# Thirty-two conditioning blocks moved to VectorE in the first projection, and entering states read into token rows in the state-space scan

## The chip, the cores and the metric

One core of one Trainium2 chip runs the whole kernel. The metric is the device time in microseconds (us) of one execution, smaller is better. The engines are named as the profile names them: PE (matrix multiply, PEld its weight loads), DVE (VectorE), ACT (ScalarE), POOL (GpSimd) and SP, which here only issues transfers.

## The reference

Two layers over 384 tokens (128 prompt tokens and 256 sample tokens) of width 1024. Each layer is a mixer (layer 0 a bidirectional state-space scan, "SSD", layer 1 a gated delta rule) and a convolutional feed-forward. What the change touches is the conditioning and the scan of layer 0:

```
ada = silu(cond) @ w_ada[i] + b_ada[i]          # i = 0, 1; 6 * 1024 columns each, for two conditions
sh_m, sc_m, gt_m, sh_f, sc_f, gt_f = split(ada, 6)
h = x * (1 + sc_m) + sh_m
proj = h @ w_in                                  # first projection: 49 blocks of 128 columns
# scan, per chunk c of 128 tokens, group g of 4 heads, per direction
y_inter = einsum('bcign,bcgrpn,bcigr->bcigrp', cc, s_prev, exp(acum))
y = y_intra + y_inter
...
```

`y_inter` is what the state that enters a chunk gives to its tokens: C times the state, scaled by the decay exp(acum) of each token and head.

## The kernel before

Every large product is split in three for precision: a weight block of 128 output columns is loaded by SP into one of four `raw` buffers, ACT rounds it to `whi` (L320), POOL forms the remainder `wlo` (L332), and PE multiplies `whi` with `hhi` and `hlo` and `wlo` with `hhi`, 24 matmuls of 128x384 to a block (L1144 to L1146). Each engine has its own program, written out in order; semaphores join them. An engine that waits holds back everything behind it in its program.

**The conditioning** is 96 blocks of `w_ada` (128 output columns each, 512 KB). 16 of them are done at the very start. The other 80, the phase `ada_rest`, are done by PE inside the scan, in the places `conditioning(g, lo, hi)`: `ada_block` (L402) multiplies the two columns of `scond` (silu of the two conditions) into a block with 8 plain fp32 matmuls whose outputs are 32 partitions high and collect in bank 3. `ADA_G` says how many blocks belong to each of the 8 groups. After the last block of a group ACT copies bank 3 to `arow` (`ada_rows`, L525), PE folds and turns it (`ada_columns`, L409), and DVE adds the bias (`ada_bias`, L413).

**The first projection** (`sin_pe`, `sin_act`, `sin_dve`) has steps s = 4 to 48, one block each. Up to s = 32, the result of a step passes through a three-tap convolution: ACT writes the centre tap (L1023), DVE adds two neighbours (L1087, L1092, four instructions), ACT applies silu (L1028). Between them the rates of the scan (`dt`) are worked out in small pieces, at fixed steps. Block s can be split into `whi` only once block s - 2 has left PE.

**The scan** (`ssd_pe`, `ssd_act`, `ssd_dve`, `ssd_pool`) goes over 8 groups g of four heads, each with three chunks u = 3g, 3g + 1, 3g + 2 (the prompt, and the two halves of the sample). In PE's program a group is: `segment(u+1)` (L1440, L1441, sums of log decays), `columns(g-1)`, `states(g)` (L1451), conditioning, `entry_decays(g,0)` (L1464), `outputs(u)` (L1489), conditioning, `turn_rows(u+3)` (L1430, L1431), `segment(u+2)`, `entry_decays(g,1)`, conditioning, `entry(g,0)` (L1476), `turn_rows(u+4)`, conditioning, `outputs(u+1)`, `segment(u+3)`, `turn_rows(u+5)`, `entry(g,1)`, conditioning, `outputs(u+2)`. Around it:

- ACT: `decays` (L1278, exp of a segment), `rows_lo` (L1311, eight copies that the next segment needs), `token_rows` (L1274, writes `xtok`), `gates_out` (writes `yhi`).
- DVE: `decayed` (L1569, `ge_s`, needs `decays`), `gates_lo` (L1611, two instructions, `ylo` from `proj` and `yhi`), `entered` (L1587 to L1590, turns the entering state's part into `y_in`), `gated_out` (L1598 to L1606), `new_state`, `masked` (L1561).
- POOL: `decay_rows` (L1355, `seg_hi`), `x_dt` (L1385), `state_weights` (L1366, `xw`), `state_decay`, `square_sums`.

DVE's order in a group is written out: `decayed(u+1)`, `conditioned`, `new_state`, `gated_out(u)`, `masked(u+3)`, `decayed(u+2)`, `gates_lo(g-1)` (from group 1 on), `entered(g,0)`, `masked(u+4)`, `gated_out(u+1)`, `decayed(u+3)`, `entered(g,1)`, `masked(u+5)`, `gated_out(u+2)`.

## Time and profile before

| | before |
|---|---|
| median of 3 runs | 1602.67 us (1597.7 to 1603.6) |
| profiled execution: time, span | 1600.62 us, 1598.7 us |
| PE busy | 1528.4 us, 96% of the span |
| PE weight loads | 1452.6 us, 91% |
| DVE, ACT, POOL busy | 872.5, 799.5, 905.3 us (55%, 50%, 57%) |
| share of the chain that ended last | PE 70%, issue 10%, DVE 9%, POOL 6%, ACT 4%, DMA 2% |
| mean granted TensorE clock | 0.974 of full speed |

The span runs from the first to the last instruction; the time has some 2 us more around it. Busy times of different engines overlap. A PE that is busy 96% of the time can only be helped by taking work from it, and only where nothing else then holds it back; so the two stretches that the change touches have to be read one by one.

### The profile page before, as it was taken

The numbers are of one execution on the slowest core, as the hardware profiler recorded it, in microseconds if no ns is written. First come the engines' busy times: TensorE is split into PE (matmuls) and PEld (weight loads), VectorE is DVE, ScalarE is ACT, GpSimd is POOL, SyncE is SP. The second block draws the span as 40 slices with busy tenths as digits, with TensorE's granted clock in tenths as the row PEclk, the third lists the DMA queues.
The fourth block names the chain that finished last, engine by engine and source line by source line (L and its number), as shares of the span: only waits on it lengthen the run. The fifth ranks groups of instructions, "written<-read, shape, count | busy, mean of one in ns | idle before, by whom it ended". The sixth has DMA issues, their size and how long they took to land.

```text
span 1598.7 us, 30956 instructions
## 1 busy us (share of the span) xinstructions
PE 1528.4 (96%) x11737; PEld 1452.6 (91%) x11737; DVE 872.5 (55%) x1814; ACT 799.5 (50%) x1461; POOL 905.3 (57%) x516
## 2 busy tenths in 40 slices
PE   8999999999999999999899999999889999999996
PEld 6999997887989999999899989778778989999996
DVE  3443105776447777613663449598873357777323
ACT  3655436776336544424766563656554345444332
POOL 2555556676563555657146556787763725555552
PEclk9999999999999999999999999999979999999998
DMA  9443437887351443434125323102123423444431
GB/s 376 122 124 114 131 121 269 307 297 279 122 151 56 129 130 120 147 123 152 53 80 173 96 92 104 41 28 54 41 81 119 148 77 106 131 120 139 140 114 40
DMA packets 58018, 209.65 MB, mean 131 GB/s; under 512 B 6320, under 2 KB 6448, under 8 KB 57648
## 3 DMA queue, kind: packets, MB, share of 16 engines
q1 hardware_dynamic: 56752, 205.96, 39.4%
q10 hardware_dynamic: 1152, 2.10, 0.4%
q8 instruction: 80, 1.31, 0.3%
q14 instruction: 34, 0.28, 0.1%
HBM read 200.63 MB, written 7.41 MB: 130 GB/s over the span
## 4 chain that ended last, share of the span: by engine, by line
PE 70%; issue 10%; DVE 9%; POOL 6%; ACT 4%; DMA 2%; POOLq 0%; SPq 0%; DVEq 0%; ACTq 0%
PE ps L900 6%; PE ps L902 6%; PE ps L901 6%; PE ps L808 6%; PE ps L810 6%; PE ps L809 6%; POOL wlo L332 4%; PE ps L1144 3%; PE ps L2884 3%; PE ps L1145 3%; PE ps L1146 3%; PE ps L2885 3%; PE ps L2886 3%; PE ps L402 2%; DVE ps L2457 2%
## 5 line engine op out<-in xcount | busy, mean ns | idle before, releaser
L332 POOL TENSOR_TENSOR wlo<-raw,whi 128x1024 fp32r<-128x1024 f32 (+1 forms) x191 | 484.3, 2536 | 416.0 <-ACT whi L320 415.7
L320 ACT ACTIVATE whi<-raw 128x1024 fp32r<-128x1024 f32 (+1 forms) x237 | 261.4, 1103 | 501.0 <-PE ps L810 186.9
L900 PE MATMUL ps<-hhi,whi 128*128 128x384 f32 x656 | 219.8, 335 | 2.5 <-POOL wlo L332 2.0
L974 DVE SCALAR_TENSOR_TENSOR evac<-ps,vec,evac 128x189 f32<-128x189 f32 (+3 forms) x440 | 166.5, 412 | 99.4 <-ACT evac L915 69.7
L902 PE MATMUL ps<-hhi,wlo 128*128 128x384 f32 x656 | 219.2, 334 | 0.0
L901 PE MATMUL ps<-hlo,whi 128*128 128x384 f32 x656 | 219.1, 334 | 0.0
L2649 POOL TENSOR_TENSOR wlo<-raw,whi 128x1024 fp32r<-128x1024 f32 x46 | 111.2, 2417 | 124.9 <-ACT whi L320 124.9
L2884 PE MATMUL ps<-hhi,whi 128*128 128x384 f32 x368 | 126.3, 343 | 1.7 <-POOL wlo L2649 1.7
L900 PEld LDWEIGHTS ps<-hhi,whi 128*128 128x128 f32 x656 | 123.1, 188 | 4.4 <-issue 3.2
L868 DVE SCALAR_TENSOR_TENSOR xr<-ps,ada,xr 128x128 f32<-128x128 f32 x64 | 23.8, 413 | 183.3 <-PE ps L810 183.2
L2886 PE MATMUL ps<-hhi,wlo 128*128 128x384 f32 x368 | 123.4, 335 | 0.0
L2885 PE MATMUL ps<-hlo,whi 128*128 128x384 f32 x368 | 123.4, 335 | 0.0
L901 PEld LDWEIGHTS ps<-hlo,whi 128*128 128x128 f32 x656 | 123.2, 188 | 0.0
L902 PEld LDWEIGHTS ps<-hhi,wlo 128*128 128x128 f32 x656 | 123.1, 188 | 0.0
L1144 PE MATMUL ps<-hhi,whi 128*128 128x384 f32 x360 | 120.5, 335 | 0.6 <-POOL wlo L332 0.6
L1146 PE MATMUL ps<-hhi,wlo 128*128 128x384 f32 x360 | 120.3, 334 | 0.0
L1145 PE MATMUL ps<-hlo,whi 128*128 128x384 f32 x360 | 120.3, 334 | 0.0
L808 PE MATMUL ps<-ghi,whi 128*128 128x384 f32 x352 | 118.6, 337 | 1.3 <-POOL wlo L332 1.3
L810 PE MATMUL ps<-ghi,wlo 128*128 128x384 f32 x352 | 117.6, 334 | 0.0
L809 PE MATMUL ps<-glo,whi 128*128 128x384 f32 x352 | 117.6, 334 | 0.0
L808 PE MATMUL ps<-yhi,whi 128*128 128x384 f32 x256 | 87.7, 343 | 2.5 <-POOL wlo L332 2.5
L809 PE MATMUL ps<-ylo,whi 128*128 128x384 f32 x256 | 86.1, 336 | 0.0
(375 smaller groups left out, 3574.2 us busy)
## 6 DMA issues: line engine op xcount, KB each, us to landing
raw<-w_in_in SPq DMA_DIRECT2D x98, 512.0 KB, 3.6
raw<-w_up_in SPq DMA_DIRECT2D x88, 512.0 KB, 3.5
raw<-w_ada_in SPq DMA_DIRECT2D x80, 512.0 KB, 4.4
raw<-w_down_in SPq DMA_DIRECT2D x32, 704.0 KB, 4.0
raw<-w_out_in SPq DMA_DIRECT2D x32, 512.0 KB, 3.6
first_ada<-w_ada_in SPq DMA_DIRECT2D x16, 512.0 KB, 10.1
qe<-e_keep SPq DMA_DIRECT2D x8, 512.0 KB, 6.7
s<-s_ssd_in SPq DMA_DIRECT2D x8, 256.0 KB, 4.0
```

The costliest lines, as they stand in the source:

```text
L320: act.activation(whi[:, z.mod(SPL), 0:p.kt * P], raw[:, b.mod(RAW), 0:p.kt * P], ACT.Copy).then_inc(hi_ready, 1)
L332: pool.tensor_tensor(wlo[:, z.mod(SPL), 0:p.kt * P], raw[:, b.mod(RAW), 0:p.kt * P], whi[:, z.mod(SPL), 0:p.kt * P].bitcast(F32), ALU.subt ...
L808: pe.matmul(out, a, rhi[:, h, :], start=(r == 0), stop=False)
L809: pe.matmul(out, a, rlo[:, l, :], start=False, stop=False)
L810: mm = pe.matmul(out, b, rhi[:, h, :], start=False, stop=(r == 2 * p.kt - 1))
L900: pe.matmul(out, a, hhi[:, k, :], start=(k == 0), stop=False)
L901: pe.matmul(out, a, hlo[:, k, :], start=False, stop=False)
L902: mm = pe.matmul(out, b, hhi[:, k, :], start=False, stop=(k == DT - 1))
L1144: pe.matmul(out, a, hhi[:, k, :], start=(k == 0), stop=False)
L2884: pe.matmul(out, a, hhi[:, k, :], start=(k == 0), stop=False)
L2885: pe.matmul(out, a, hlo[:, k, :], start=False, stop=False)
L2886: mm = pe.matmul(out, b, hhi[:, k, :], start=False, stop=(k == DT - 1))
```

## The change

Two edits, and some moves that make room for them.

1. **Thirty-two of the 80 conditioning blocks leave the scan.** In the first projection, SP loads them four at a time (`mid_load`, 2 MB each, eight times) into `mid_raw`. DVE multiplies and sums them (`mid_product`, 128 instructions of 128x512, 16 to a load) in banks 6 and 7 and leaves sums in `mid_sum`. PE adds them over the partitions with 8 matmuls of 32x128 (`mid_fold`), ACT copies the row (`mid_rows`), PE turns it (`mid_columns`), DVE adds the bias (`mid_bias`); each of these four happens eight times. `ADA_G` shrinks: groups have 8, 6, 6, 6, 6, 6, 5, 5 blocks where they had 14, 10, 10, 10, 9, 9, 9, 9.
2. **The entering state is read into token rows.** `entry_decays` is gone on PE and on ACT. `entry` multiplies C (stationary) with the state (moving, 256 columns), which puts tokens on partitions; `entered` on DVE scales by the decay of each token and head straight from `dec_s` and adds the two directions into `y_in`; `outputs` for the two sample chunks gets four more matmuls (two for each half) that turn `y_in` back into the same bank. `gated_out` loses its addition.
3. The `dt` pieces of the projection come three steps earlier, and their sums go to banks 5 and 4.

```diff
+        MID_AT = (20, 23, 28, 33, 37, 40, 43, 46)
+        MID_LOAD = {20: 2, 26: 3, 31: 4, 36: 5, 40: 6, 43: 7}
+        MID_BIAS = {MID_AT[b] + 2: b for b in range(3)}
+        MID_STEP = {s: 2 if s < 12 else 3 for s in range(9, CONV_T + 1)}
+        def mid_load(sp, b):
+            if b < 2:
+                sp.wait_ge(blk_done, SPL + FIRST)
+            else:
+                sp.wait_ge(ada_acc, MID_OPS * (b - 1))
+            j = ADA_1 + MID_B * b
+            sp.dma_start(mid_raw[:, b % 2, :, :], io["w_ada"][j:j + MID_B].rearrange("b p n -> p b n")).then_inc(first_in[b % 2], 16)
...
+            if t == 0:
+                i = dve.tensor_scalar(run, w, one, None, ALU.mult)
+            elif t < DT - 1:
+                i = dve.scalar_tensor_tensor(run, w, one, run, ALU.mult, ALU.add)
+            else:
+                if b and c == 0:
+                    dve.wait_ge(ada_used, ADA_1 + b)
+                i = dve.scalar_tensor_tensor(mid_sum[:, c, :, :], w, one, run, ALU.mult, ALU.add)
+            i.then_inc(ada_acc, 1)
...
+        def mid_fold(pe, b):
+            pe.wait_ge(ada_acc, MID_OPS * (b + 1))
+            pe.wait_ge(ada_ready, 1 + DT + b)
+            pe.wait_ge(dt_dec, 1)
+            for n in range(2 * MID_B):
+                q = 32 * (n % 4)
+                mm = pe.matmul(ps[q:q + 32, MID_BANK, 0:P], mid_pick[:, 31 - n:63 - n], mid_sum[:, n % 2, n // 2, :],
+                               tile_position=(0, q), start=(n < 4), stop=(n >= 4))
...
+                if s in MID_AT:
+                    mid_fold(pe, MID_AT.index(s))
+                if s - 2 in MID_AT:
+                    mid_columns(pe, MID_AT.index(s - 2))
...
-        ADA_G = (0, 14, 24, 34, 44, 53, 62, 71, ADA_2)
+        ADA_G = (0, 8, 14, 20, 26, 32, 38, 43, ADA_2)
...
                 for d, s in enumerate((s0, s1) if c == LAT1 else (s1, s0)):
-                    for q in range(2):
-                        mm = pe.matmul(ps[:, 4 + k, (2 * d + q) * P:(2 * d + q + 1) * P], s[:, b, d, q * P:(q + 1) * P],
-                                       proj[:, 24 + g, tokens(c)], start=True, stop=True)
+                    mm = pe.matmul(ps[:, 4 + k, d * 256:(d + 1) * 256], proj[:, 24 + g, tokens(c)], s[:, b, d, :],
+                                   start=True, stop=True)
...
+                    if c != CTX:
+                        if q == 0:
+                            pe.wait_ge(s_bw, 2 * g + c)
+                        for h in (2 * q, 2 * q + 1):
+                            r = 64 * (h % 2)
+                            mm = pe.matmul(ps[r:r + 64, 6 + u % 2, q * P:(q + 1) * P],
+                                           y_in[:, c - 1, h * SSD_P:(h + 1) * SSD_P], ident, tile_position=(0, r),
+                                           start=False, stop=True)
...
-                dve.tensor_tensor(w, w, e_in[:, k, 1, :], ALU.mult).then_inc(s_fw, 1)
-                dve.tensor_tensor(y_in[:, k, :], f, e_in[:, k, 0, :], ALU.mult).then_inc(s_fw, 1)
-                dve.wait_ge(s_fw, 2 * n + 2)
-                dve.tensor_tensor(y_in[:, k, :], y_in[:, k, :], w, ALU.add).then_inc(s_bw, 1)
+                dve.tensor_tensor(y_dir[:, k, :].rearrange("p (d h n) -> p d h n", d=2, h=4),
+                                  ps[:, 4 + k, :].rearrange("p (d h n) -> p d h n", d=2, h=4), dec, ALU.mult).then_inc(s_fw, 1)
+                dve.wait_ge(s_fw, n + 1)
+                dve.tensor_tensor(y_in[:, k, :], y_dir[:, k, 0:256], y_dir[:, k, 256:512], ALU.add).then_inc(s_bw, 1)
```

**PE in the scan**, group 3 before, from `entry_decays(g,1)` to the segment behind `outputs(u+1)`. `small` holds the rates, `scond` the conditions, `s` the states, `ge_s` the decayed scores:

```order
L1464 MATMUL ps<-masks,small 64x128 x8
L402 MATMUL ps<-raw,scond 32x128 x16
L1476 MATMUL ps<-proj,s_84 128x128 x2
L1476 MATMUL ps<-proj,s_91 128x128 x2
L1430 MATMUL ps<-masks,proj 128x128 x3
L1431 MATMUL ps<-proj 128x128
L402 MATMUL ps<-raw,scond 32x128 x16
L1489 MATMUL ps<-ge_s,xdt 64x128 x8
L1440 MATMUL ps<-seg_hi,tri_r 128x512
```

The same place of the changed kernel, whose rows carry its own line numbers (L412 is `ada_block`, L1551 `entry`, L1519 and L1520 `turn_rows`, L1565 and L1574 `outputs`):

```order
L412 MATMUL ps<-raw,scond 32x128 x16
L1551 MATMUL ps<-s_87,proj 128x256
L1551 MATMUL ps<-s_94,proj 128x256
L1519 MATMUL ps<-masks,proj 128x128 x3
L1520 MATMUL ps<-proj 128x128
L1565 MATMUL ps<-ge_s,xdt 64x128 x4
L1574 MATMUL ps<-masks,y_in 64x128 x2
L1565 MATMUL ps<-ge_s,xdt 64x128 x4
L1574 MATMUL ps<-masks,y_in 64x128 x2
L1529 MATMUL ps<-seg_hi,tri_r 128x512
```

Eight `entry_decays` matmuls and the two conditioning blocks between `turn_rows` and `outputs` are gone, and between the two halves of `outputs` stands a reader of `y_in`.

**DVE in the scan**, at the same place, before (`ylo` is `gates_lo`):

```order
L1569 TENSOR_TENSOR ge_s<-ps,gm_s 128x1024
L1611 SCALAR_TENSOR_TENSOR ylo<-proj,vec,yhi 128x384 x2
L1587 TENSOR_TENSOR ps<-ps,e_in 128x256
L1588 TENSOR_TENSOR y_in<-ps,e_in 128x256
L1590 TENSOR_TENSOR y_in<-y_in,ps 128x256
L1561 TENSOR_TENSOR gm_s<-ps,masks 128x256
L1598 TENSOR_TENSOR ps<-ps,y_in 128x256
L1601 SCALAR_TENSOR_TENSOR ps<-proj,vec,ps 128x128 x2
```

and after:

```order
L1651 TENSOR_TENSOR ge_s<-ps,gm_s 128x1024
L1690 SCALAR_TENSOR_TENSOR ylo<-proj,vec,yhi 128x384 x2
L1670 TENSOR_TENSOR y_dir<-ps,small 128x512
L1673 TENSOR_TENSOR y_in<-y_dir 128x256
L1643 TENSOR_TENSOR gm_s<-ps,masks 128x256
L1680 SCALAR_TENSOR_TENSOR ps<-proj,vec,ps 128x128 x2
```

`entered` stands where it stood, behind `ge_s` and both `ylo`; it has two instructions for three, and the addition of `y_in` behind it is gone.

**SP in the projection**, after, from the last constant on (before, one loop of `raw` loads stands there):

```order
L3080 DMA tri_130<-negtri_in 128x1024
L619 DMA mid_raw<-w_ada_in 128x4x1024 x2
L301 DMA raw<-w_in_in 128x1024 x12
L619 DMA mid_raw<-w_ada_in 128x4x1024
L301 DMA raw<-w_in_in 128x1024 x6
```

Two loads of 2 MB stand ahead of that of block 8, and one ahead of that of block 20.

## Rows read from the trace of the kernel before

**Rows 1.** Projection and scan: stretch, PE, PEld, DVE, ACT, POOL busy, PEclk, DMA.

```profile
45.00:237.50 192.50, 191.87 (x1120) 191.26 (x1119) 57.28 (x143) 93.99 (x137) 104.38 (x44) 1.00 0.40 123
237.50:400.20 162.70, 155.74 (x2347) 126.48 (x2346) 107.50 (x216) 111.67 (x304) 113.49 (x109) 0.99 0.80 285
```

**Rows 2.** One step of the projection, in order of time, all engines.

```profile
58.38 1.06 ACT L320 ACTIVATE whi<-raw 128x1024 fp32r<-128x1024 f32 x1 [2.13 <-PE ps L1146]
...
59.51 2.40 POOL L332 TENSOR_TENSOR wlo<-raw,whi 128x1024 fp32r<-128x1024 f32 x1 [1.76 <-ACT whi L320]
...
60.03 0.74 DVE L1087 SCALAR_TENSOR_TENSOR evac<-ps,vec,evac 128x127 f32<-128x127 f32 x2 [2.64 <-ACT evac L1023]
...
62.53 1.06 ACT L320 ACTIVATE whi<-raw 128x1024 fp32r<-128x1024 f32 x1 [2.13 <-PE ps L1146]
```

**Rows 3.** PE in group 3 of the scan, in order of time.

```profile
305.96 0.50 PE L1440 MATMUL ps<-seg_hi,tri_r 128*128 128x512 f32 x1
...
306.99 0.29 PE L409 MATMUL ps<-vec,arow 128*128 128x20 f32 x2
...
314.71 1.09 PE L1464 MATMUL ps<-masks,small 128*64 128x128 f32 x16
315.74 1.08 PE L402 MATMUL ps<-raw,scond 128*32 128x128 f32 x32
316.75 1.16 PE L1476 MATMUL ps<-proj,s 128*128 128x128 f32 x8
317.74 0.49 PE L1430 MATMUL ps<-masks,proj 128*128 128x128 f32 x3
...
318.39 1.08 PE L402 MATMUL ps<-raw,scond 128*32 128x128 f32 x32
319.40 1.09 PE L1489 MATMUL ps<-ge_s,xdt 128*64 128x128 f32 x16
320.42 0.50 PE L1440 MATMUL ps<-seg_hi,tri_r 128*128 128x512 f32 x1
...
325.04 0.50 PE L1440 MATMUL ps<-seg_hi,tri_r 128*128 128x512 f32 x1
```

**Rows 4.** DVE in group 3, in order of time.

```profile
315.44 1.23 DVE L1569 TENSOR_TENSOR ge_s<-ps,gm_s 128x1024 f32<-128x1024 f32 x1 [0.59 <-ACT ps L1278]
316.78 2.73 DVE L1611 SCALAR_TENSOR_TENSOR ylo<-proj,vec,yhi 128x384 fp32r<-128x384 f32 x2
319.44 0.42 DVE L1587 TENSOR_TENSOR ps<-ps,e_in 128x256 f32<-128x256 f32 x1
```

**Rows 5.** ACT in group 3, in order of time.

```profile
317.63 2.44 ACT L1311 ACTIVATE seg_lo<-masks,tok_lo 128x128 fp32r<-128x128 f32 x8
...
321.66 0.58 ACT L1278 ACTIVATE ps<-ps 128x512 f32<-128x512 f32 x1 [1.22 <-PE ps L1441]
```

**Rows 6.** POOL in group 3, in order of time.

```profile
316.30 1.90 POOL L1355 TENSOR_TENSOR seg_hi<-masks,tok_hi 128x1024 fp32r<-128x1024 f32 x1
318.16 1.83 POOL L1366 TENSOR_TENSOR xw<-xtok,small 128x256 f32<-128x256 f32 x2
```

**Rows 7.** The same DVE place in group 1.

```profile
278.64 1.86 DVE L1611 SCALAR_TENSOR_TENSOR ylo<-proj,vec,yhi 128x384 fp32r<-128x384 f32 x2
```

**Rows 8.** DVE groups by shape, projection: busy us, mean ns | idle before.

```profile
L1092 DVE SCALAR_TENSOR_TENSOR evac<-ps,vec,evac 128x255 f32<-128x255 f32 x32 | 15.2, 474 | 0.0
...
L1092 DVE SCALAR_TENSOR_TENSOR evac<-ps,vec,evac 128x127 f32<-128x127 f32 x32 | 11.2, 350 | 1.1
```

**Rows 9.** DMA issues of the page: KB each, median us to landing.

```profile
raw<-w_in_in SPq DMA_DIRECT2D x98, 512.0 KB, 3.6
```

**Rows 10.** Two us at the scan's start (columns as in group 1).

```profile
242.00:244.00 2.00, 2.00 (x29) 1.68 (x32) 0.42 (x1) 0.49 (x1) 1.64 (x3) 0.57 0.98 379
```

**Rows 11.** PE there, in order of time.

```profile
241.85 0.55 PE L1430 MATMUL ps<-masks,proj 128*128 128x128 f32 x3 [1.95 <-DVE gm_s L1561]
...
242.76 1.93 PE L402 MATMUL ps<-raw,scond 128*32 128x128 f32 x32
```

More of the change, by code:

```diff
@@ L54 @@
 ADA_1 = 2 * DT
-ADA_2 = 2 * ADA_T - ADA_1
+MID = 8
+MID_B = 4
+MID_OPS = 2 * DT
+ADA_M = MID * MID_B
+ADA_2 = 2 * ADA_T - ADA_1 - ADA_M
 SPL = 2
@@ L270, in trunk @@
         ln_std, ln_stat = sem("ln_std"), sem("ln_stat")
-        x_kept, tri_ready = (sem(x) for x in ("x_kept", "tri_ready"))
+        x_kept, ada_acc = (sem(x) for x in ("x_kept", "ada_acc"))
         def raw_free(sp, at):
@@ new lines, in mid_product @@
+        def mid_product(dve, m):
+            b, t, c = m // MID_OPS, m % MID_OPS // 2, m % 2
+            w = mid_raw[:, b % 2, :, t * P:(t + 1) * P]
+            run = ps[:, SUM_BANK + c, :].rearrange("p (b n) -> p b n", b=MID_B)
+            one = scond[:, t, ZW + c:ZW + c + 1]
+            if t == 0 and c == 0:
+                dve.wait_ge(first_in[b % 2], 64 + 16 * (b // 2 + 1))
+            if m > 1:
+                dve.wait_ge(ada_acc, m - 1)
+            if t == 0:
[7 more added lines that the diff above has]
+            i.then_inc(ada_acc, 1)
@@ L1129, in sin_dve @@
                                       ALU.subtract).then_inc(tok_split, 1)
-                if s == 22:
+                if s == 19:
                     dve.wait_ge(dt_dec, 1)
                     dve.tensor_tensor(wdt, dec_s[:, :, 64:128], tok_s[:, 0], ALU.mult).then_inc(dt_tok, 1)
+                if s == min(MID_STEP):
+                    mid_begin(dve)
+                for _ in range(MID_STEP[s] if s in MID_STEP else 0):
+                    mid_product(dve, m)
+                    m += 1
+                if s in MID_BIAS:
+                    mid_bias(dve, MID_BIAS[s])
+            for m in range(m, MID * MID_OPS):
+                if m > 5 * MID_OPS and m % MID_OPS == DT:
+                    mid_bias(dve, m // MID_OPS - 2)
+                mid_product(dve, m)
+            for b in range(MID - 2, MID):
+                mid_bias(dve, b)
         def sin_pe(pe):
@@ L1333, in ssd_act @@
                     gates_out(g - 1)
-                entry_decays(g, 1)
                 if more:
@@ L1453, in states, with entry @@
                     mm.then_inc(s_st, 1)
-            def entry_decays(g, k):
-                c = LAT1 + k
+            def entry(g, k):
+                b, c = g % 2, LAT1 + k
                 if k == 0:
                     pe.wait_ge(s_stout, g + 1)
-                else:
-                    pe.wait_ge(s_new, 2 * g + 2)
-                for d, m in enumerate(("le", "ge")):
-                    for h in range(4):
-                        n, r, col = (2 * d + h // 2) * P, 64 * (h % 2), 4 * g + 32 * d + h
-                        mm = pe.matmul(ps[r:r + 64, 4 + k, n:n + P], tok_s[:, 1, c, col:col + 1].to_broadcast([P, SSD_P]),
-                                       mask(m), tile_position=(0, r), start=True, stop=True)
-                mm.then_inc(s_eb, 1)
-            def entry(g, k):
-                b, c = g % 2, LAT1 + k
-                pe.wait_ge(s_ee, 2 * g + k + 1)
-                if k == 0:
                     pe.wait_ge(s_s0[b], 16 * (g // 2 + 1))
@@ L1521, in ssd_pe @@
                     conditioning(g, 0, 2)
-                entry_decays(g, 0)
                 outputs(u)
@@ L1529, in ssd_pe @@
                 segment(u + 2)
-                entry_decays(g, 1)
                 if g:
@@ L3003, in _ @@
             sp.dma_start(tri32[:], io["negtri"]).then_inc(consts_in, 16)
-            steps(sp, FIRST + RAW, N_IN, lambda j: load_block(sp, sin, j))
+            mid_load(sp, 0)
+            mid_load(sp, 1)
+            for s in range(FIRST + RAW, N_IN):
+                if s in MID_LOAD:
+                    mid_load(sp, MID_LOAD[s])
+                load_block(sp, sin, Idx(s))
             ssd_sp(sp)
```

118 lines of the change are left out of this document (68 added, 50 removed).

## The prediction

> **What bounds the kernel now.** I read the page first (PE busy 96%, 70% of the chain), then the two stretches that change [rows 1]. In both PE is the bound: busy 191.87 of 192.5 us in the projection and 155.74 of 162.7 us in the scan. So work taken from PE counts in full only if no other engine is right behind it. The timelines tell that.
>
> In the projection a step takes 4.15 us (58.38 to 62.53) [rows 2]. ACT's split starts when block s - 2 leaves PE, POOL ends its part at 61.91, and PE takes up that block at about 62.4: about 0.45 us to spare. The taps start 1.65 us into a step and take 1.5 us (0.74 twice), so DVE is idle for 2.6 us [rows 2].
>
> In the scan a group takes 19.08 us, from 305.96 to 325.04 [rows 3], and PE runs through it without a wait. Take as t = 0 the end of `segment(u+2)`, 314.71. ACT's exp and DVE's `ge_s` end at t = 1.96, the two `ylo` run from t = 2.07 to 4.8, and only then, at t = 4.73, does `entered(g,0)` start [rows 4]. Its input was ready at t = 3.03, when L1476 ended (317.74) [rows 3]. So DVE is 1.7 us late with it; that costs nothing, because before no PE instruction of the group waits for `y_in`.
>
> **The change part by part, PE's work.**
> - *Conditioning out of the scan.* L402 x32 is two blocks and takes 1.01 us start to start (315.74 to 316.75) [rows 3]: 0.505 us a block, 32 blocks 16.2 us less.
> - *`entry_decays` out.* L1464 x16 takes 1.03 us (314.71 to 315.74) [rows 3], twice in each of 8 groups: 16.5 us less.
> - *`entry`*: the same 512 columns a call, about 1.0 us as now (316.75 to 317.74) [rows 3]; nothing.
> - *`outputs`*: L1489 x16 takes 1.02 us for eight matmuls (319.40 to 320.42) [rows 3]; four more of the same form are 0.51 us, in 16 calls 8.2 us more.
> - *Folds and columns in the projection.* A fold is eight matmuls of the form of a block, 0.505 us; a column matmul lasts 0.29 with its overlap [rows 3], I take half. Eight of each: 4.0 + 1.1 = 5.1 us more.
>
> Without waits that would be 19.4 us less.
>
> **The waits that come in, projection.** A product of 512 elements isn't in the trace. DVE with one operand in PSUM takes 350 ns for 127 and 474 ns for 255 elements [rows 8], so 0.97 ns an element and 0.73 us for 512; the shorter of the rows' overlaps takes that to 0.66 us start to start. Three of them and the taps are 3.5 to 3.7 us of 4.15: they fit, and only at single steps is something late.
> - `mid_bias(0)` stands behind the taps and products of DVE's step 22, so it ends about 1.75 + 1.5 + 2.0 + 0.2 = 5.45 us after block 22. PE wants it for the second fold after columns and one block, 4.3 us after block 22: **1.1 us** wait (0 to 1.5).
> - Loads: two `mid_load`, 4.2 MB, stand ahead of block 8's on SP's queue and are issued at about 45.6, when the first four blocks are done. At 379 GB/s, the best 2 us of the row [rows 10], they and block 8 move in 12.4 us; with the some 2 us that a lone 512 KB load has beyond its 1.4 us of transfer (3.6 in all) [rows 9] it lands near 60. ACT takes block 8 at 58.38 [rows 2]; less the 0.45 to spare, **about 1 us** (0 to 3). The later loads land before their blocks are wanted by my count (the next, ahead of block 20, by 1 us).
>
> The projection becomes 5.1 + 1.1 + 1 = 7.2 us longer.
>
> **The waits that come in, scan.** Now `outputs(u+1)` can't pass its middle before `y_in` is there. After the change PE is there at t = 1.01 (conditioning) + 1.0 (`entry`) + 0.65 (`turn_rows`) + 0.5 = 3.15. DVE still starts `entered` at t = 4.73; `y_dir`, 512 elements, lies between 0.42 us for 256 [rows 4] and 1.23 for 1024, I take 0.69, then 0.42 and two hand-overs of 0.04: `y_in` is ready at 5.9. **PE waits 2.7 us.** Then 1.0 us for the rest and 1.03 for `segment(u+3)` end at t = 7.95. ACT's `rows_lo` (317.63, 2.44 us) ends near t = 4.9 once `entry_decays` is gone from ACT [rows 5] and doesn't hold it. `exp`, `ge_s` and `entered(g,1)` follow each other: 0.15 + 0.5 + 1.2 + 1.2 = 3.05, so 11.0. PE meanwhile does `turn_rows`, `entry` and half of `outputs(u+2)`, 2.05: **1.0 us** more wait. The rest to the next t = 0 is PE's own work: 1.0 + 1.03 + 0.15 + 2.03 + 1.01 + 1.02 + 1.01 + 0.55 + 1.03 = 8.8. A group takes 11.0 + 8.8 = **19.8 us, against 19.08**: the relief is eaten by the two waits.
> - Groups 3 to 6: 4 x 0.7 = 2.8 us longer.
> - Groups 1 and 2, where the `ylo` pair takes 1.86 us instead of 2.73 [rows 7]: about 19.0 each, 0.2 us shorter together.
> - Group 0 has no `ylo` and 6 blocks fewer; there ACT's `rows_lo` holds the segment instead, and waits of 1 us each remain: 2.3 us shorter up to group 1.
> - Group 7: one block more stands before its `segment`, and its end has both waits: 1.1 longer; PE's wait for the first `wlo` behind the scan goes, 0.7 shorter.
>
> Sum for the scan: +0.7 us, instead of 24.5 less.
>
> **The clock.** A wait of 1.95 us before 241.85 [rows 11] is followed by a granted clock of 0.57 over 2 us, so mostly the 1.2 GHz level [rows 10]; there L402 x32 takes 1.93 instead of 1.08 us [rows 3, 11]. Waits of 2.7 us now come in four groups and of about 1.9 in three. If a fall as long as that follows, it costs 1 to 1.6 us. I take half of them: **+4.4 us** (0 to 11). The Trainium skill, TensorE: Matmul & The Clock Gate, "What's actually happening", says that idleness throttles the clock and activity releases it; rows 10 and 11 agree, and it speaks against this change.
>
> The profiled execution becomes 1600.6 + 7.2 + 0.7 + 4.4 = 1613. It is 2.05 us below the median of the runs, so I forecast 1615 us.
>
> What makes `ylo` long: it has two operands in SBUF, and its 2.73 us lie over POOL's `seg_hi` (316.30, 1.90) and `xw` [rows 4, 6]. The Trainium skill, SBUF — State Buffer, "Who interferes with whom", says that such a DVE instruction and a POOL instruction that reads SBUF exclude each other. The trace agrees.
>
> **The rivals.**
> 1. *The forecast*: `y_in` is late behind `ylo`, the scan keeps its length, the projection grows. 1606 to 1624 us. 0.52.
> 2. *The waits are shorter*: POOL and DVE meet otherwise and the `ylo` pair takes 1.2 to 1.9 us everywhere, and the clock stays. At 1.2, a group is 18.3 us; the scan is then 7 us shorter, with the projection's 7 longer: 1596 to 1606. For: groups 1 and 2 [rows 7]. Against: from group 3 on the pair starts inside `seg_hi` [rows 6]. 0.22.
> 3. *Faster*: `y_in` is in time, by DVE reaching `entered` at t = 2.0, before `ylo`. Then groups are near 17 us (`rows_lo` holds `segment(u+3)` 0.8 us) and the time is 1602.7 - 16 + 7 = 1594 or less. It decides if `y_in` is there by t = 3.15; DVE's program has `ylo` ahead, so it takes a much shorter pair. 0.08.
> 4. *The addition into `y_in` gets blocked too*: its operands are both in SBUF, so a `seg_hi` of 1.90 us [rows 6] may hold it, up to 1.9 us in each group, 13 us: 1615 to 1628. It follows from what holds `ylo` above (the same section of the SBUF page); at t = 5.4 POOL has only `xw` or nothing [rows 6], so mostly not. 0.08.
> 5. *DVE or the loads fall behind in the projection*, the three products taking 0.9 us or the 2 MB loads landing 3 us late, three or more times, or the clock falls in every group: 1622 to 1635. 0.10.
>
> **How the numbers follow.** This kernel's measurement tells about 0.5%, 8 us. The low end takes in most of rival 2, the high end most of 4 and the lower part of 5: 1602 to 1626. Faster than 1594.7 is rival 3 and a little of 2: 0.1. Above 1610.7: three quarters of 1, 4 and 5: 0.57. The rest, 0.33, is no change.
>
> **What would show it.** Right: the scan stays within 5 us of its 162.7, PE's largest new wait is L1574 for DVE's `y_in`, 2 to 3 us in groups 3 to 6; the projection's stretch grows by 6 to 9 us; DVE's products last 0.7 us; half-clock stretches appear in the scan. Wrong: no wait at L1574 above 1 us, or a group of 17 us; or waits of PE for `wlo` or of ACT for `raw` that recur in the projection.

## The result and the profile after

| | before | after |
|---|---|---|
| median of the runs, us | 1602.35 (1597.7 to 1603.6, 4 runs) | 1623.48 (1621.42 to 1624.02, 4 runs) |
| ratio | | 1.0135 (95%: 1.0121 to 1.0150) |
| profiled execution: time, span, us | 1600.6, 1598.7 | 1623.36, 1621.6 |

The change makes the kernel 21 us slower, 1.35%. PE has less to do (busy 1517.8 us) and waits more. To find where, cut both traces at the same three events: the first matmul of block 4, the last matmul of the projection, and the first matmul of the output projection behind the scan. Starts are read from PE's timelines, each of one profiled execution; block 4 starts at 45.6 to 47.6 us in all the traces here, so the first row is within what single executions differ by.

| stretch | before, us | after, us | difference | predicted |
|---|---|---|---|---|
| up to block 4 | 45.64 | 46.59 | +0.95 | 0 |
| projection, blocks 4 to the last | 192.35 | 203.91 | +11.56 | +7.2 |
| scan up to group 1's `segment(u+2)` | 37.48 | 36.04 | -1.44 | -2.3 |
| groups 1 and 2, from one `segment(u+2)` to the next | 38.14 | 38.28 | +0.14 | -0.2 |
| groups 3 to 5 | 57.03 | 61.66 | +4.63 | +2.1 |
| group 6 | 19.43 | 23.89 | +4.46 | +0.7 |
| group 7's end | 11.08 | 14.11 | +3.03 | +0.4 |
| behind the scan | 1197.55 | 1197.12 | -0.43 | 0 |
| the clock, in the scan | | | part of the rows above | +4.4 |
| sum | 1598.7 | 1621.6 | +22.9 | +12.3 |

These are the two stretches, in the columns of [rows 1], and then the two places in the scan, beside the one at its start that the kernel before has too, where the granted clock was 0.50, the lower of its two levels (1.2 and 2.4 GHz).

```profile
46.20:250.00 203.80, 199.91 (x1261) 195.32 (x1260) 142.25 (x281) 94.94 (x146) 104.14 (x44) 1.00 0.54 199
250.00:424.00 174.00, 139.55 (x1641) 105.95 (x1642) 106.64 (x187) 102.64 (x288) 116.70 (x110) 0.95 0.50 176
392.40:399.20 6.80, 5.20 (x26) 4.36 (x27) 3.45 (x8) 1.61 (x6) 1.27 (x2) 0.50 0.03 9
416.30:423.10 6.80, 5.03 (x28) 3.47 (x28) 3.73 (x6) 0.00 (x0) 3.84 (x2) 0.50 0.44 152
```

In the projection PE is still the bound (199.91 of 203.80 us). In the scan its work fell from 155.74 to 139.55 us and the stretch became longer: 34 us of it PE is idle. The view of waits says for whom (us in total, times, the longest), in the scan:

```profile
PE ps L1574 <- DVE y_in L1673: 24.5, 16, 5.0
PE ps L412 <- DMA raw<-w_ada_in: 6.2, 9, 1.8
...
PE ps L1529 <- ACT seg_lo L1402: 1.2, 2, 0.7
```

and in the projection:

```profile
PE ps L1236 <- POOL wlo L342: 2.9, 3, 1.7
PE ps L657 <- DVE ps L639: 1.0, 1, 1.0
```

PE's timeline in group 3, which answers to [rows 3]; t = 0 is 325.92, where the first conditioning block (L412) stands behind the segment:

```profile
325.92 0.65 PE L412 MATMUL ps<-raw,scond 128*32 128x128 f32 x16
326.97 0.64 PE L412 MATMUL ps<-raw,scond 128*32 128x128 f32 x16 [0.40 <-DMA raw<-w_ada_in]
327.54 1.13 PE L1551 MATMUL ps<-s,proj 128*128 128x256 f32 x4
...
329.15 0.66 PE L1565 MATMUL ps<-ge_s,xdt 128*64 128x128 f32 x8
332.36 0.44 PE L1574 MATMUL ps<-masks,y_in 128*64 128x128 f32 x4 [2.55 <-DVE y_in L1673]
...
337.57 0.44 PE L1574 MATMUL ps<-masks,y_in 128*64 128x128 f32 x4 [0.98 <-DVE y_in L1673]
```

and DVE's, which answers to [rows 4]:

```profile
327.99 2.99 DVE L1690 SCALAR_TENSOR_TENSOR ylo<-proj,vec,yhi 128x384 fp32r<-128x384 f32 x2
330.90 0.68 DVE L1670 TENSOR_TENSOR y_dir<-ps,small 128x512 f32<-128x512 f32 x1
331.61 0.69 DVE L1673 TENSOR_TENSOR y_in<-y_dir 128x256 f32<-128x256 f32 x1
...
336.37 0.68 DVE L1670 TENSOR_TENSOR y_dir<-ps,small 128x512 f32<-128x512 f32 x1
337.09 0.42 DVE L1673 TENSOR_TENSOR y_in<-y_dir 128x256 f32<-128x256 f32 x1
```

PE stands in front of `y_in`'s four matmuls from about 329.8. At that moment DVE is in the second `ylo`, which is written ahead of `y_dir`. This is the wait that was forecast (2.7 and 1.0 us; it took 2.55 and 0.98). The first wait of groups 4, 5 and 6 is 1.16, 2.79 and 3.57 us; in group 4 PE had already waited 1.78 us for a load just before. `y_in` ends at t = 6.38, forecast 5.9: the pair of `ylo` takes 2.99 us where 2.73 was read before, and the addition takes 0.69 where a free one takes 0.42 (the row at 337.09).

The longest single wait is at group 7's end. All engines but PEld, in order of time:

```profile
413.55 1.89 DVE L1690 SCALAR_TENSOR_TENSOR ylo<-proj,vec,yhi 128x384 fp32r<-128x384 f32 x2
...
415.21 4.93 POOL L342 TENSOR_TENSOR wlo<-raw,whi 128x1024 fp32r<-128x1024 f32 x2 [0.18 <-ACT whi L330]
415.37 0.68 DVE L1670 TENSOR_TENSOR y_dir<-ps,small 128x512 f32<-128x512 f32 x1
416.08 1.85 DVE L1673 TENSOR_TENSOR y_in<-y_dir 128x256 f32<-128x256 f32 x1
...
417.99 0.69 PE L1574 MATMUL ps<-masks,y_in 128*64 128x128 f32 x4 [4.98 <-DVE y_in L1673]
418.47 1.07 PE L1565 MATMUL ps<-ge_s,xdt 128*64 128x128 f32 x8
...
419.89 2.08 PE L1551 MATMUL ps<-s,proj 128*128 128x256 f32 x4
```

The 256-element addition takes 1.85 us, over four times its free time, over POOL's split of the next stage's weights; it ends at 417.93, 0.28 us behind the first of POOL's two (417.65). It isn't what makes this wait the longest, though: counted from `segment(u+2)` (410.37 here, 324.82 in group 3), `y_in` ends at 7.56 us against 7.48 in group 3, because the `ylo` pair is 1.10 us shorter and the addition 1.16 longer. PE stands in front of it 2.35 us earlier (2.64 against 4.99), because no conditioning block and no `turn_rows` are left between. `y_dir`, with one operand in PSUM, takes its usual 0.68 over the same POOL instruction. Behind the 4.98 us of idleness `entry` (L1551) takes 2.08 us instead of 1.02.

In the projection DVE's products, by shape (busy us, mean ns | idle before), and the two new waits of PE that are largest:

```profile
L639 DVE SCALAR_TENSOR_TENSOR ps<-mid_raw,scond,ps 128x512 f32<-128x512 f32 x96 | 65.5, 748 | 0.0
...
L643 DVE SCALAR_TENSOR_TENSOR mid_sum<-mid_raw,scond,ps 128x512 f32<-128x512 f32 x16 | 11.4, 742 | 3.2 <-PE ps L657 3.2
```

```profile
65.13 0.41 PE L1236 MATMUL ps<-hhi,whi 128*128 128x384 f32 x1 [1.74 <-POOL wlo L342]
...
138.86 0.65 PE L657 MATMUL ps<-mid_sum,mid_pick 128*32 128x128 f32 x16 [1.02 <-DVE ps L639]
139.44 0.44 PE L1236 MATMUL ps<-hhi,whi 128*128 128x384 f32 x1
```

A product takes 0.75 us, forecast 0.73. The wait at 65.13 is block 8, late behind the two `mid_load`; the wait at 138.86 is the second fold, late behind `mid_bias(0)`. Both were forecast, at 1 and 1.1 us.

### The profile page after: what moved, and what is told of

Same layout as the page of the kernel before. It is cut to its first block, busy times and chain, and to the rows that moved or that the text cites. A ratio compares the mean times of both kernels' runs of the same rounds, so it can differ in the third digit from the quotient of the medians.

```text
span 1621.6 us, 29779 instructions
## 1 busy us (share of the span) xinstructions
PE 1517.8 (94%) x11177; PEld 1436.0 (89%) x11177; DVE 953.6 (59%) x1921; ACT 791.6 (49%) x1454; POOL 904.9 (56%) x516
## 4 chain that ended last, share of the span: by engine, by line
PE 61%; issue 14%; DVE 12%; POOL 8%; ACT 4%; DMA 1%; POOLq 0%; ACTq 0%; DVEq 0%; SPq 0%
PE ps L973 6%; PE ps L975 6%; PE ps L974 6%; POOL wlo L342 6%; PE ps L881 6%; PE ps L882 6%; PE ps L883 6%; PE ps L2961 3%; PE ps L2963 3%; PE ps L2962 3%; DVE ps L2534 2%; DVE small L2532 2%; PE ps L1236 1%; PE ps L1238 1%; PE ps L1237 1%
```

## The experiments

Theories: **A**, what the scan loses it loses at the `y_in` wait, since DVE's program has `ylo` ahead of `entered`; **B**, the conditioning blocks' removal and the projection carry the loss; **C**, something that `entry_decays` did for others (cover for a transfer, distance between two waits) is gone. Medians are of all runs of a kernel; lengths of stretches, waits and clocks are from its one profiled execution. The kernel before took 1602.1, 1601.0 and 1600.9 us (medians of 13, 24 and 23 runs) beside the three batches, 1 to 4, 5 to 8 and 9 to 11.

**1. `entered` ahead of `ylo`.**

```diff
                 decayed(u + 2)
+                entered(g, 0)
                 if g:
                     gates_lo(g - 1)
-                entered(g, 0)
```

> The changed kernel with one move on DVE: entered(g,0) stands ahead of gates_lo(g-1) instead of behind it. Theory (PE waits for y_in because y_in stands behind the ylo pair): the first wait of PE for y_in, 2.6 to 2.8 us in groups 3 to 5 and 3.6 and 5.0 in groups 6 and 7, falls below 0.5 us; the second (1.0 us) stays or becomes 1.3, since decayed(u+3) now stands behind ylo; groups 3 to 6 take about 18.8 us instead of 20.6; both falls of the clock in groups 6 and 7 go. Together some 16 us less: 1607 us (1603 to 1612). Rival (the scan is held by the loads of w_ada or by POOL, and PE would wait for something else in the same place): within 3 us of the changed kernel, 1621 to 1624.

Measured: 1611.47 us (1610.15 to 1616.54), ratio 1.0071 (1.0047 to 1.0096); 12 us less by one call that moves up. The waits in the scan:

```profile
PE ps L1574 <- DVE y_in L1673: 14.0, 12, 2.9
PE ps L412 <- DMA raw<-w_ada_in: 8.8, 12, 2.0
```

The first `y_in` wait is 0.60 us at most in groups 1 to 6, the second stays at 0.94 to 0.98, as A says. The scan takes 161.62 us, 12.4 less. Part of that is the clock: this scan has one stretch at a granted clock of 0.50 (409.9 to 413.3), the changed kernel's has three, 17.1 us in all. It came out 4 us above the expectation because waits for `raw` took part of the place (2.6 us more than in the changed kernel), and group 7's end kept two waits of 1.97 and 2.91 us beside POOL's split.

**2. Only the scan's half of the change** (`entry` and `entered` as after, `entry_decays` gone, all 80 conditioning blocks left on PE in the scan and the stages where they were):

```diff
-                entry_decays(g, 0)
                 outputs(u)
...
                 segment(u + 2)
-                entry_decays(g, 1)
```

> The kernel before with the second edit alone (entering states into token rows); conditioning stays in the scan with 14, 10, 10, 10, 9, 9, 9, 9 blocks, the projection is as before. Theory: PE reaches the middle of outputs(u+1) at 4.2 us after segment(u+2), y_in is there at 6.0 to 6.4, so it waits 1.8 to 2.2 us from group 3 on and 1 us in groups 1 and 2; a conditioning pair covers the second wait; a group takes about 20.3 us against 19.08 from group 3 on. 1608 us (1605 to 1612). Rival (PE's work decides, the edit takes 8.2 us of matmuls from PE): 1595 us. Rival (edit 2 is harmless, edit 1 alone makes the loss): 1600 to 1604.

Measured: 1611.71 us (1609.44 to 1614.46), ratio 1.0068 (1.0047 to 1.0089). The size is near the expectation, the reason isn't. The waits in the scan:

```profile
PE ps L402 <- DMA raw<-w_ada_in: 14.3, 14, 3.2
PE ps L1477 <- DVE y_in L1576: 3.5, 9, 0.8
```

PE waits for loads, and hardly for `y_in`, which becomes ready behind them. Before, `entry_decays` stood between two pairs of conditioning blocks, and the waits for `raw` in that scan were 2.7 us in 4 times. There are four `raw` buffers, so a load can start only when the block four places earlier is done; with some 1 us of work less between pairs, its time until it is wanted is that much shorter. The loads also land later, by the page's issues (KB each, median us to landing), before

```profile
raw<-w_ada_in SPq DMA_DIRECT2D x80, 512.0 KB, 4.4
```

and in this kernel

```profile
raw<-w_ada_in SPq DMA_DIRECT2D x80, 512.0 KB, 5.4
```

So C holds: one thing that `entry_decays` did was to give time to the loads. In the profiled execution the scan took 175.64 us, 12.5 more than before, and the stages behind it 7.0 less; the loss in the scan is thus larger than the time tells, and part of it are two stretches at half clock that the kernel before has not (from 344.5 and from 405.9).

**3. Only the conditioning's half** (the 32 blocks done by DVE, scan as before but without them):

```diff
+                entry_decays(g, 0)
                 outputs(u)
...
                 segment(u + 2)
+                entry_decays(g, 1)
```

(against the changed kernel, with `entry`, `entered` and `gated_out` as before)

> The kernel before with the first edit alone (32 conditioning blocks by DVE in the projection, dt pieces three steps earlier); entry_decays and the old entered stay. Theory: the projection is 11 us longer as in the changed kernel; in the scan no PE instruction waits for y_in, a group takes about 18.2 us (rows_lo on ACT holds the segment 0.5 to 0.7 us twice) against 19.08, group 0 is 3 us shorter, in all 9 us less. 1605 us (1601 to 1609). Rival (16.2 us of PE's work gone count in full in the scan): 1598 us. Rival (the loss lies in moving the conditioning itself): 1615 or more.

Measured: 1605.16 us (1600.13 to 1608.98, 10 runs), ratio 1.0017 (0.9999 to 1.0035), as expected. The scan takes 156.02 us, 7.1 less than before, where 16.2 us of PE's work were taken out. The rest went into a wait for ACT:

```profile
PE ps L1537 <- ACT seg_lo L1408: 10.3, 15, 1.2
```

The projection's 203.51 us take back 11.2. The two halves alone measure +3 and +10 us against the kernel before, and together +21. With both out, PE waits 24.5 us for `y_in`; with `entry_decays` alone out it was 3.5, and the rest of the time it waited for loads. B doesn't explain the scan, but it carries half of the loss: 11.6 of 22.9 us lie in the projection. Alone, the conditioning's half gets 7.1 of them back in the scan; together with the scan's half it gets none back.

**4. The projection's waits** (loads 0 and 1 ahead of those of blocks 10 and 13 and no longer of block 8, load 5 ahead of block 37 and not 36, `mid_bias` ahead of the step's products; the three moves were tried together):

```diff
-        MID_LOAD = {20: 2, 26: 3, 31: 4, 36: 5, 40: 6, 43: 7}
+        MID_LOAD = {10: 0, 13: 1, 20: 2, 26: 3, 31: 4, 37: 5, 40: 6, 43: 7}
...
+                if s in MID_BIAS:
+                    mid_bias(dve, MID_BIAS[s])
                 for _ in range(MID_STEP[s] if s in MID_STEP else 0):
...
-                if s in MID_BIAS:
-                    mid_bias(dve, MID_BIAS[s])
...
-            mid_load(sp, 0)
-            mid_load(sp, 1)
```

> The changed kernel with three moves in the projection and none in the scan: the first two 2 MB loads of conditioning blocks stand ahead of the loads of blocks 10 and 13 instead of both ahead of block 8, the sixth ahead of block 37 instead of 36, and DVE adds the bias ahead of the products of its step. Theory: PE's waits of 1.74, 0.51, 1.02 and 0.62 us in the projection go, 3.9 us, and the 7.3 us of folds and columns with their hand-overs stay: 1619.6 us (1618 to 1621). Rival (what makes the projection longer is DVE or memory traffic as such, and waits move elsewhere): 1622 to 1624.

Measured: 1620.83 us (1618.32 to 1621.55), ratio 1.0121 (1.0103 to 1.0139). The projection takes 200.19 us, 3.72 less, and one wait is left in it, 0.63 us at block 10. The kernel before has one of the same size, at block 13. So folds and columns cost 200.19 - 192.35 = 7.8 us, 0.98 us for each of the eight, where the forecast had 0.64. A fold takes 0.58 us start to start (138.86 to 139.44) and not 0.505; the rest is what the hand-overs between block, fold, column and block add, which weren't counted. Read from the starts of the blocks: a step takes 4.16 us, with a fold in it 4.83, the next 4.27, that with the column 4.30, the one behind it 4.25.

The scan, which this experiment doesn't touch, took 1.7 us more than in the changed kernel (175.67), with group 3 at 21.86 us for 20.56. The clock did it. Behind group 3's wait, 2.25 us here and 2.55 in the changed kernel, this execution has a stretch at half clock that the other hasn't:

```profile
329.20:332.60 3.40, 3.40 (x19) 2.58 (x14) 1.03 (x3) 0.35 (x1) 0.00 (x0) 0.50 0.03 11
```

In it, from the first L1574 to `entry`, PE takes 4.17 us (328.67 to 332.84) for 2.61.

**5. The second wait filled** (1, and the third pair of conditioning blocks moved between `entry(g, 1)` and `outputs(u + 2)`):

```diff
                 segment(u + 2)
-                if g:
-                    conditioning(g, 5 if last else 4, 8 if last else 6)
...
                 entry(g, 0)
...
                 entry(g, 1)
...
+                if g:
+                    conditioning(g, 5 if last else 4, 8 if last else 6)
                 outputs(u + 2)
```

> The kernel of e1_entered_first with one more move on PE: the third pair of conditioning blocks of a group leaves its place ahead of entry(g,0) and stands between entry(g,1) and outputs(u+2), where PE waits 0.94 to 0.98 us for y_in. Theory (that wait is a fixed latency from segment(u+3) over exp, ge_s and entered(g,1), and a pair of blocks fits into it; and the loads of w_ada get 4 us more before they are used): the second wait falls under 0.1 us, the waits for w_ada of 0.6 to 2.0 us in the groups go, a group takes 17.3 to 17.8 us instead of 18.1 to 19.8, some 8 us less: 1603 us (1600 to 1607). Rival (DVE or ACT is the bound of a group by now, the wait moves on): within 2 us of e1_entered_first, 1610 to 1613.

Measured: 1612.49 us (1606.28 to 1617.29), ratio 1.0077 (1.0051 to 1.0102), not faster than experiment 1: the expectation fails. The second wait is gone, and the first is back: 1.46 us in groups 1 and 2, 1.71 to 2.03 in groups 3 to 6, since PE now gets to it a pair of blocks earlier. In group 3:

```profile
323.39 1.90 POOL L1444 TENSOR_TENSOR seg_hi<-masks,tok_hi 128x1024 fp32r<-128x1024 f32 x1
323.39 0.68 DVE L1664 TENSOR_TENSOR y_dir<-ps,small 128x512 f32<-128x512 f32 x1
324.11 1.47 DVE L1667 TENSOR_TENSOR y_in<-y_dir 128x256 f32<-128x256 f32 x1
...
325.63 0.44 PE L1574 MATMUL ps<-masks,y_in 128*64 128x128 f32 x4 [2.03 <-DVE y_in L1667]
```

The addition now starts inside `seg_hi`, at 324.11, and ends at 325.58, 0.29 us behind it. In the other groups, too, the first addition is slow: 0.90 us in groups 0 to 2, 1.15 to 1.47 in 3 to 6 (the expectation of 9 says 0.42 elsewhere; that is wrong). The profiled execution is the fastest of the five, 6 us below their median, and has three stretches at half clock; what the slower ones lost more isn't in a trace. The blocked addition is the prediction's rival 4, in a kernel that brings the two together; in the changed kernel itself only `xw` and `wlo` met it.

**6. Experiments 4 and 5 together** (all three moves of 4):

```diff
-        MID_LOAD = {20: 2, 26: 3, 31: 4, 36: 5, 40: 6, 43: 7}
+        MID_LOAD = {10: 0, 13: 1, 20: 2, 26: 3, 31: 4, 37: 5, 40: 6, 43: 7}
```

> The kernel of e5_filled_wait with the three moves of e4_projection_waits. Theory: the two sets of waits are in different stretches and add up, 3.7 us less than e5_filled_wait in the projection: 1599.5 us (1596 to 1603), 0 to 5 us below the kernel before. Rival (whatever is gained in the projection is lost to loads or the clock in the scan, as seemed so in e4): same as e5_filled_wait within 1 us.

Measured: 1607.07 us (1602.55 to 1610.66, 12 runs), ratio 1.0030 (1.0016 to 1.0044), 7.6 above the expectation. The scan takes 160.56 us, and the addition is blocked as in 5 (duration ns, min/median/max):

```profile
L1667 DVE TENSOR_TENSOR y_in<-y_dir x16: 424/870/1460, 268.6 to 405.1; 128x256 f32<-128x256 f32 x16
```

**7. Another block for group 6's wait** (the changed kernel with the blocks dealt out so that group 6 has six of them and group 0 seven):

```diff
-        ADA_G = (0, 8, 14, 20, 26, 32, 38, 43, ADA_2)
+        ADA_G = (0, 7, 13, 19, 25, 31, 37, 43, ADA_2)
```

> The changed kernel with one number per group moved in ADA_G: groups have 7, 6, 6, 6, 6, 6, 6, 5 blocks instead of 8, 6, 6, 6, 6, 6, 5, 5, so one block goes from group 0 to group 6. PE's work is the same. Theory (in group 6 the fifth block's absence makes the wait for y_in 3.57 us instead of 2.8, and behind it the clock falls to 1.2 GHz for 6.8 us): the wait of group 6 becomes 2.8 us, no fall there, the group behind takes 20.6 us instead of 23.9, 3.3 us less: 1620 us (1618.5 to 1622). Rival (the longer last period comes from loads or from the order at the end of the scan): 1623 to 1624.

Measured: 1625.21 us (1622.45 to 1628.04), ratio 1.0137 (1.0112 to 1.0162): a miss, the 3.3 us that I expected didn't come. Group 6's 3.57 us wait shrank to 2.16 and its clock fall went, but falls came in groups 1 and 3 (21.11 us for 19.13 and 22.11 for 20.56) and in the projection, which nothing in the edit touches (1.5 us). That in group 1 came behind a wait for a load:

```profile
291.75 1.08 PE L412 MATMUL ps<-raw,scond 128*32 128x128 f32 x16 [2.02 <-DMA raw<-w_ada_in]
292.76 2.08 PE L1551 MATMUL ps<-s,proj 128*128 128x256 f32 x4
```

So which wait is followed by a fall doesn't follow from its length alone: here one of 2.02 us was, in the changed kernel those of 2.55 (group 3) and 2.79 (group 5) weren't.

**8. Experiment 2 with the orders of 1 and 5** (`entered` first, third pair behind `entry(g, 0)`):

```diff
                 segment(u + 2)
+                entry(g, 0)
                 if g:
...
-                entry(g, 0)
                 turn_rows(u + 4)
```

> The kernel of e2_scan_only (all conditioning in the scan) with entered(g,0) ahead of gates_lo on DVE and the third pair of conditioning blocks behind entry(g,0) on PE instead of ahead of it. Theory (what e2 lost are waits for w_ada loads, 14 us in all, because without entry_decays the pairs of blocks stand too close for four buffers, and the wait for y_in lies under them): both shrink, a group takes 18.3 to 18.8 us: 1599 us (1595 to 1605). Rival (memory can't deliver the blocks at the faster pace, loads land in 5.4 instead of 4.5 us whatever the order): 1606 to 1612.

Measured: 1607.87 us (1605.38 to 1612.07, 10 runs), ratio 1.0042 (1.0029 to 1.0056). With all 80 blocks on PE it's the loads that bind, in this order too:

```profile
PE ps L402 <- DMA raw<-w_ada_in: 13.9, 18, 1.4
```

That is what 2 had shown, and the 1599 us that I expected took the loads for curable by order. The conditioning's half is thus what makes room for the scan's half: it takes 32 of the 80 loads out of the scan. Two orders were tried with all 80; whether that of experiment 10 would do with them wasn't.

**9. The addition with one operand in PSUM** (6, and `entered` in three instructions again, so that the addition reads one operand in SBUF and one in PSUM):

```diff
-                dve.tensor_tensor(y_in[:, k, :], y_dir[:, k, 0:256], y_dir[:, k, 256:512], ALU.add).then_inc(s_bw, 1)
+                f, w = ps[:, 4 + k, 0:256], ps[:, 4 + k, 256:512]
+                dve.tensor_tensor(w.rearrange("p (h n) -> p h n", h=4), w.rearrange("p (h n) -> p h n", h=4),
+                                  dec[:, 1], ALU.mult).then_inc(s_fw, 1)
+                dve.tensor_tensor(y_in[:, k, :].rearrange("p (h n) -> p h n", h=4), f.rearrange("p (h n) -> p h n", h=4),
+                                  dec[:, 0], ALU.mult).then_inc(s_fw, 1)
+                dve.wait_ge(s_fw, 2 * n + 2)
+                dve.tensor_tensor(y_in[:, k, :], y_in[:, k, :], w, ALU.add).then_inc(s_bw, 1)
```

> The kernel of e6_filled_and_projection with entered in three instructions instead of two: the backward half is scaled in place in PSUM, the forward half into y_in, and then added, so that the addition reads one operand from SBUF and one from PSUM instead of two from SBUF. In e5 the addition took 1.47 us in group 3, over POOL's seg_hi, and 0.42 elsewhere. Theory (two SBUF operands are held up by POOL's instruction): the addition takes 0.42 us in every group, y_in is ready 1.0 us earlier from group 3 on although 0.1 us of work is added, PE's first wait goes from 2.0 to 1.0 us there; 5 us less: 1602.5 us (1599.5 to 1605). Rival (the addition is slow for its own shape or inputs): the same length again, and 1607 to 1609 us.

Measured: 1602.96 us (1594.84 to 1608.98, 12 runs), ratio 1.0004 (0.9987 to 1.0021), as expected. The addition, now over a `seg_hi` in the same place:

```profile
322.21 1.90 POOL L1444 TENSOR_TENSOR seg_hi<-masks,tok_hi 128x1024 fp32r<-128x1024 f32 x1
323.05 0.42 DVE L1670 TENSOR_TENSOR y_in<-y_in,ps 128x256 f32<-128x256 f32 x1
```

and all sixteen (duration ns, min/median/max):

```profile
L1670 DVE TENSOR_TENSOR y_in<-y_in,ps x16: 420/421/422, 268.1 to 403.3; 128x256 f32<-128x256 f32 x16
```

0.42 us where 5 had 1.47, with the same elements and the same POOL instruction beside it: it's the place of the operands that decides. What remains in a group is 1.04 us for `y_in` and 0.80 us for ACT's `rows_lo`. The scan took 158.92 us, 1.6 less than in 6; groups 1, 3 and 5 took 19.5 us and groups 2 and 4 18.1. This execution has a stretch at half clock in each of the three, and the groups between, with the same waits of 1.05 and 0.80 us, have none. That of group 1:

```profile
288.30:291.70 3.40, 3.40 (x12) 2.59 (x10) 2.32 (x5) 2.33 (x8) 0.39 (x1) 0.50 0.00 0
```

**10. The first wait filled too** (9, with the second pair moved between `turn_rows(u + 4)` and `outputs(u + 1)`):

```diff
                 outputs(u)
-                if g:
-                    conditioning(g, 2, 5 if last else 4)
...
                 if g:
-                    conditioning(g, 8 if last else 6, 10 if last else 8)
+                    conditioning(g, 2, 5 if last else 4)
                 outputs(u + 1)
```

(the line that is taken out last named blocks that no group has any longer)

> The kernel of e9_sum_from_psum with the second pair of conditioning blocks of a group moved from behind outputs(u) to between turn_rows(u+4) and outputs(u+1), into what is left of the first wait for y_in. Theory: the wait of 1.0 us is filled, segment(u+3) then waits 0.7 us for ACT's rows_lo, a group takes 17.0 to 17.4 us instead of 17.2 to 18; 2 to 5 us less than e9: 1599 us (1596 to 1602). Rival (PE's wait moves whole to rows_lo, or to POOL's x_dt): same as e9 within 1 us.

Measured: **1593.78 us** (1590.0 to 1594.89, 6 runs), ratio **0.9947** (0.9930 to 0.9965): faster than both kernels, and 5 us better than expected. Group 4:

```profile
336.57 1.08 PE L412 MATMUL ps<-raw,scond 128*32 128x128 f32 x32
...
338.27 0.44 PE L1574 MATMUL ps<-masks,y_in 128*64 128x128 f32 x4
...
340.17 0.47 PE L1529 MATMUL ps<-seg_hi,tri_r 128*128 128x512 f32 x1 [0.80 <-ACT seg_lo L1402]
...
342.94 1.08 PE L412 MATMUL ps<-raw,scond 128*32 128x128 f32 x32
...
344.61 0.44 PE L1574 MATMUL ps<-masks,y_in 128*64 128x128 f32 x4
```

Two blocks stand in front of each reader of `y_in`, and neither reader waits; so it is in groups 1 to 5, while group 0 keeps both waits of 1.04 us. A group takes 17.3 us against 19.08 before, the scan 148.57 us (14.6 less), and the loads land in 4.3 us again. Against 9 a group is 0.8 us shorter; the groups with half clock there are 2.2 shorter, since this scan has one such stretch (259.8 to 263.2) where that one has four. That is why it came out better than expected. The two stretches:

```profile
46.20:246.50 200.30, 199.66 (x1262) 195.45 (x1260) 142.18 (x281) 94.78 (x146) 103.88 (x44) 1.00 0.56 202
246.50:395.00 148.50, 133.59 (x1641) 103.08 (x1641) 101.67 (x204) 102.81 (x288) 115.52 (x110) 0.99 0.58 199
```

PE's busy time in the scan is 22 us below that of [rows 1], its idle time 14.9 us against 7.0; 5.1 us of it are the waits of about 0.8 us for ACT's `rows_lo`, which is now what a further change would meet.

**11. Experiment 3 with the moves of 4.**

```diff
-        MID_LOAD = {20: 2, 26: 3, 31: 4, 36: 5, 40: 6, 43: 7}
+        MID_LOAD = {10: 0, 13: 1, 20: 2, 26: 3, 31: 4, 37: 5, 40: 6, 43: 7}
```

> The kernel of e3_conditioning_only (first edit alone, old entry_decays) with the three moves of e4_projection_waits. Theory: 3.6 us less than e3 in the projection, the scan as in e3 (groups of 18.7 us, held twice by rows_lo): 1601.5 us (1599 to 1603.5), no change against the kernel before: 7.4 us of folds and columns put into the projection against 7 us won in the scan. Rival (the projection's waits hid something): 1604 to 1606.

Measured: 1600.86 us (1598.48 to 1603.87, 12 runs), ratio 1.0001 (0.9990 to 1.0012), as expected. The conditioning's half alone brings nothing: it costs 7.8 us in the projection and gives 4.6 in the scan (158.60; the same scan took 156.02 in 3, which had no stretch at half clock where this one has two); the 3 us between them don't show in the medians. So the gain of 10 against 11, 7 us, is the scan's half in an order in which it can be had. One rival is untested: 11 keeps the old order, and its 9.8 us of waits for `seg_lo` might be filled too.

## Why the prediction was right, and where its sizes were off

Forecast 1615 us in 1602 to 1626, slower most likely; measured 1623.5. The direction and the mechanism (rival 1) held, but two of the signs that the prediction named for being right did not come: the scan was to stay within 5 us of its length and grew by 10.8, the projection was to grow by 6 to 9 us and grew by 11.6. The median is 8.5 us above the forecast; the profiled executions are 22.9 us apart where 12.3 were forecast, and these 10.6 us are made up as follows.

- **The `y_in` wait in the scan: right, with its cause shown.** 2.55 and 0.98 us for 2.7 and 1.0 (group 3), and experiment 1 takes nearly all of the first away by putting `entered` ahead of `ylo`. *"A group takes 19.8 us"* was 0.76 short: 20.56, of which 0.52 are the longer `ylo` pair (2.99) and the blocked addition (0.69). Three groups: 2.5 us. PE's busy time in the scan was to fall by 24.5 us; in experiment 10, with as much half clock as before, it fell by 22.1.
- **Groups 6 and 7.** The forecast treated group 6 like group 3. It has one block fewer between `segment` and `entry`, so PE reaches `y_in` earlier and waits 3.57 us. For group 7 it had both waits as elsewhere; they are 4.98 and 0.19. It missed that PE has neither a conditioning block nor `turn_rows` left there and arrives 2.35 us earlier, and that POOL already works on the next stage's `wlo`, under which the addition takes 1.85 us and uses up what the shorter `ylo` pair gives. Beyond forecast and clock the two groups are together some 2.3 us; moving a block to group 6 (experiment 7) shortens its wait.
- **The clock: right size, by luck.** Forecast 4.4 us by falls in half of seven groups, 1 to 1.6 us each. There were two falls besides the one at the scan's start, which before has too, and each was longer and cost some 2 us. In group 6 what takes 2.61 us in group 3 (332.36 to 334.97, from L1574 to L1551) takes 4.84 (394.00 to 398.84): 2.2 us. In group 7 the first `y_in` matmul to the end of `entry` is longer by about 1.9 us, by `entry`'s 2.08 for 1.02 and 0.9 in the 1.9 us ahead of it. Together 4.1 us. The same scan in experiment 4 had one fall more, so the count is not the kernel's alone.
- **Waits in the projection: right places, small sizes.** 1.74 us at block 8 (forecast 1) and 1.02 at the second fold (1.1); 0.62 us at a later block (192.38) was not forecast. Experiment 4 removes all three, the first two by the causes that the prediction gave. Some 1.6 us of the 10.6.
- **Folds and columns: the term that was mis-sized most.** *"4.0 + 1.1 = 5.1 us more"*; experiments 4, 6, 9, 10 and 11 each show a projection of 200.2 us, so 7.8 us, 2.7 more. A block's 0.505 us is its price in a run of blocks; put alone between others, with a column matmul behind it, it costs 0.98.
- **The loads in the scan: not in the prediction.** It said that conditioning out and `entry_decays` out are PE work removed, and took the loads for hidden. In the changed kernel 6.2 us of waits for `raw` stand in the scan (2.7 before), some 4 of them ahead of a `y_in` wait that they only shorten; in experiments 2 and 8 they are PE's largest wait.

What is left is 0.95 us up to block 4, 1.2 us in groups 0 to 2, and less than 1 us the other way elsewhere.

Rival 2 (a `ylo` pair of 1.2 to 1.9 us everywhere) fell: only in groups 1, 2 and 7 is the pair at 1.9. Rival 4 stands in part (0.47 us in group 0, 0.27 in groups 3 to 6, where `xw` and not `seg_hi` holds the addition, 1.43 in group 7). Rival 3, `y_in` in time, is what experiment 10 builds, by orders on PE and DVE that the change doesn't have; its 17 us a group were measured as 17.3.

**Still open.** Which idle stretch is followed by a lower clock (in experiment 9 one of 1.05 us was, in the changed kernel 2.79 wasn't), and why 512 KB loads land up to 1 us later when `entry_decays` is gone. Since the same scan had 17.1 us at half clock in the changed kernel and 20.5 in experiment 4, and none in 3 and 6.8 in 11, a difference of 1 to 3 us between two scans can be the clock's alone. Behind the scan the same code took 1190.5 us (experiment 2, mean granted clock 0.97) to 1198.9 us (experiment 7, 0.96) in these profiled executions, so single spans are compared here by stage only.

## What to carry to other kernels

Before work is taken off the engine that bounds, list what that work was hiding: loads on their way, and instructions of the next engine that stand ahead of the awaited one. Here both came to light, and PE's busy time in the scan fell by 16 us while the scan grew by 11. Where a wait appears, first put the awaited instruction first in its engine's program and move independent work of the waiting engine into the wait; with such moves, three more in the projection and one changed operand, +21 us became -7. When DVE's result is awaited while GpSimd is busy, keep one operand in PSUM.
